# Masked attention of a second transformer stack: the copy of a unit's values out of PSUM goes from VectorE to ScalarE, and the join of the split maxima goes to the unit's end

## What was changed

`copy_mixed` moves from VectorE's program, where it came after the first bias add of the next unit, to ScalarE's, where it comes after `log_sums` of the same unit; the scale by `neg_lam` is done by the activation's own scale. The join of the split maxima moves from the end of `maxima(n, 1)` to the start of `split_maxima(n)`. Both stay instructions on tiles of the same size.

```diff
 [scalar]
+            def copy_mixed(n):
+                u = UNITS_B[n]
+                act.wait_ge(mixed.sem, mixed.at(layer, K * (n + 1)))
+                if u.get("onto") and n:
+                    act.wait_ge(pooled.sem, pooled.at(layer, pool_steps(n)))
+                out = part_y[:, :] if u.get("onto") else y[:, u["y"], :]
+                scale = M["neg_lam"][:, 0:1] if u.get("half") else 1.0
+                nc.scalar.activation(out, ps[:, 6, :], ACT.Copy, scale=scale).then_inc(copied.sem, 1)
...
                 if n + 1 < U:
                     rows_of_maxima(n + 1)
                     log_sums(n)
+                    copy_mixed(n)
 [vector]
                 last.then_inc(maxed.sem, 1)
-                if step == 1:
-                    dve.wait_ge(maxed.sem, maxed.at(layer, K * n + 2))
-                    nc.vector.tensor_tensor(top[:, :, 2:4], top[:, :, 2:4], top[:, :, 4:6], ALU.max).then_inc(joined.sem, 1)
             def split_maxima(n):
+                dve.wait_ge(maxed.sem, maxed.at(layer, K * n + 2))
+                nc.vector.tensor_tensor(top[:, :, 2:4], top[:, :, 2:4], top[:, :, 4:6], ALU.max).then_inc(joined.sem, 1)
                 dve.wait_ge(maxed.sem, maxed.at(layer, K * (n + 1)))
                 dve.wait_ge(joined.sem, joined.at(layer, n + 1))
...
-            def copy_mixed(n):
-                u = UNITS_B[n]
-                dve.wait_ge(mixed.sem, mixed.at(layer, K * (n + 1)))
-                if u.get("onto") and n:
-                    dve.wait_ge(pooled.sem, pooled.at(layer, pool_steps(n)))
-                out = part_y[:, :] if u.get("onto") else y[:, u["y"], :]
-                if u.get("half"):
-                    ins = nc.vector.tensor_scalar(out, ps[:, 6, :], M["neg_lam"][:, 0:1], None, ALU.mult)
-                else:
-                    ins = nc.vector.tensor_copy(out, ps[:, 6, :])
-                ins.then_inc(copied.sem, 1)
...
                 add_bias(n, 0)
                 if n == 0:
                     compressed(1)
-                else:
-                    copy_mixed(n - 1)
                 if n == 8:
                     scale_differential(0)
                 if following:
                     maxima(n + 1, 1)
```

## The program it belongs to

```python
def _masked_softmax(logits, mask):
    s = jnp.where(mask, logits, NEG_INF_2)
    m = jnp.max(s, axis=-1, keepdims=True)
    e = jnp.where(mask, jnp.exp(s - m), 0.0)
    return e / jnp.maximum(jnp.sum(e, axis=-1, keepdims=True), TINY)

# second_block, per layer: 4 heads of 64 in each group, 512 queries and keys
o_mb = moba_attention(mb_q, mb_k, mb_v, bias_moba)            # softmax(q k + bias) v
o_ns = g[0] * o_cmp + g[1] * o_slc + g[2] * o_win             # nsa: three gated branches
w    = p[:, :, 0] - lam * p[:, :, 1]                          # differential: two softmaxes
o_df = jnp.einsum('bhqk,bhkd->bhqd', w, v)
mixed = jnp.concatenate([o_sb, o_mb, o_ns, o_df], axis=-1)
x = x + mixed @ w_out[layer]
```

## Where the time went without the edit

| | |
|---|---|
| time, median of 3 runs | 2991.28 us (2985.55 to 2999.12) |
| the profiled execution's own time | 2981.94 us |
| its span in the trace | 2980.2 us |
| TensorE (PE) busy | 2866.4 us (96%) |
| VectorE (DVE) busy | 1425.5 us (48%) |
| ScalarE (ACT) busy | 1062.9 us (36%) |
| GpSimd (POOL) busy | 220.8 us (7%) |
| mean granted TensorE clock | 0.973 of full speed |

### Profiler output for the unedited kernel

The page is one execution under the profiler, slowest core; times in us unless marked ns, Lnnn a source line. Parts: engine busy times, 40 slices in busy tenths (PEclk is TensorE's granted clock), DMA queues, the critical chain, the costliest instruction groups (busy, mean ns, idle before and its releaser), DMA issues. The chain is left out here.

```text
span 2980.2 us, 46483 instructions
## 1 busy us (share of the span) xinstructions
PE 2866.4 (96%) x18586; PEld 2455.7 (82%) x18586; DVE 1425.5 (48%) x2295; ACT 1062.9 (36%) x1478; POOL 220.8 (7%) x206
## 2 busy tenths in 40 slices
PE   8999999999999999999999989999999988999998
PEld 7986899999997789999887546788888754678886
DVE  3743477741673267782333554433433365443342
ACT  3244433322334443332233333432323333342232
POOL 0001300001000220001000022000010002200001
PEclk9989999999998999999999899999999988999999
DMA  3200322222220132223232001222232200122223
GB/s 125 98 29 20 131 85 86 92 88 86 77 85 15 43 122 98 85 76 104 84 137 98 29 1 57 85 98 89 95 104 96 96 29 1 57 85 99 94 91 111
DMA packets 44784, 237.04 MB, mean 80 GB/s; under 512 B 4894, under 2 KB 14750, under 8 KB 21872
## 3 DMA queue, kind: packets, MB, share of 16 engines
q1 hardware_dynamic: 34976, 222.09, 21.4%
q10 hardware_dynamic: 9680, 13.17, 1.3%
HBM read 233.09 MB, written 11.59 MB: 82 GB/s over the span
## 5 line engine op out<-in xcount | busy, mean ns | idle before, releaser
L161 PE MATMUL psum<-u_up_a_hi,w_a_hi 128*128 128x264 f32 x1408 | 376.2, 287 | 5.4 <-DVE u_up_a_lo L1895 5.0
L162 PE MATMUL psum<-u_up_a_lo,w_a_hi 128*128 128x264 f32 x1408 | 373.1, 285 | 0.0
L152 DVE TENSOR_TENSOR w_mlp_b_lo<-ring,w_mlp_b_hi 128x1024 fp32r<-128x1024 f32 x128 | 156.9, 1226 | 329.7 <-ACT w_mlp_b_hi L145 329.7
L164 PE MATMUL psum<-u_up_a_hi,w_a_lo 128*128 128x264 f32 x1408 | 286.1, 284 | 0.0
L152 DVE TENSOR_TENSOR w_a_lo<-ring,w_a_hi 128x1024 fp32r<-128x1024 f32 (+1 forms) x154 | 187.1, 1216 | 206.7 <-ACT w_a_hi L145 204.2
L161 PEld LDWEIGHTS psum<-u_up_a_hi,w_a_hi 128*128 128x128 f32 x1408 | 265.1, 188 | 13.2 <-DVE u_up_a_lo L1895 9.7
L145 ACT ACTIVATE w_a_hi<-ring 128x1024 fp32r<-128x1024 f32 (+1 forms) x154 | 161.6, 1051 | 295.2 <-PE psum L164 294.0
L162 PEld LDWEIGHTS psum<-u_up_a_lo,w_a_hi 128*128 128x128 f32 x1408 | 264.7, 188 | 0.1
L145 ACT ACTIVATE w_mlp_b_hi<-ring 128x1024 fp32r<-128x1024 f32 x128 | 135.9, 1062 | 300.0 <-PE psum L164 299.3
L164 PEld LDWEIGHTS psum<-u_up_a_hi,w_a_lo 128*128 128x128 f32 x1408 | 219.4, 189 | 0.0
L161 PE MATMUL psum<-u_up_b_hi,w_mlp_b_hi 128*128 128x512 f32 x512 | 199.6, 390 | 1.0 <-DVE u_up_b_lo L502 1.0
(11 more groups left out here) (457 smaller groups left out, 6481.7 us busy)
## 6 DMA issues: line engine op xcount, KB each, us to landing
ring<-in_wup SPq DMA_DIRECT2D x44, 1024.0 KB, 4.9
ring<-in_wup_b SPq DMA_DIRECT2D x32, 1024.0 KB, 4.8
ring<-in_wdown_b SPq DMA_DIRECT2D x32, 1024.0 KB, 4.8
ring<-in_win SPq DMA_DIRECT2D x22, 1024.0 KB, 4.9
ring<-in_wdown SPq DMA_DIRECT2D x32, 704.0 KB, 4.1
ring<-in_win_b SPq DMA_DIRECT2D x12, 1024.0 KB, 4.8
near_copies<-near_rows ACTq DMA_DIRECT2D x2, 4608.0 KB
ring<-in_wout SPq DMA_DIRECT2D x8, 1024.0 KB, 4.9
```

The lines of the kernel that those rows point to most:

```text
L152: nc.vector.tensor_tensor(W["lo"][:, buf, 0:n], W["tiles"][:, slot, at:at + n], W["hi"][:, buf, 0:n].bitcast(F32), ALU.subtract).then_inc( ...
L161: nc.tensor.matmul(out[c], a_hi, b_hi, start=start, stop=False)
L162: nc.tensor.matmul(out[c], a_hi, b_lo, start=False, stop=False)
L164: mm = nc.tensor.matmul(out[c], a_lo, b_hi, start=False, stop=stop)
```

## Forecast, written ahead of the run

TensorE was taken to set the pace in attention units, waiting at their starts for VectorE and ScalarE. Savings of 16 us of waiting plus 6 us of clock, from 2991.28 us, gave 2969 us, range 2953 to 2985.

## Measured

The edit saved 1.0% of the run time.

The changed kernel takes 2962.51 us (2957.56 to 2968.34) against 2991.28 us: ratio 0.9897, 95% interval 0.9868 to 0.9926, so some 29 us less (medians of five runs each; a ratio is estimated from all runs and can differ a little from the quotient of two medians). The range of the prediction holds it.

The account below looks back on a forecast made before the run.

Parts of the forecast that it names:

- The chain ahead of the second exponential paces TensorE: At each attention unit's start TensorE waits for VectorE and ScalarE; in the unit shown, 1.02 us for the second exponential.
- GpSimd seems to hold the join: End of step 1 of the maxima: the 0.79 us join ends with GpSimd's operation, and can take 0.16 us.
- Copy and join both leave the chain, 0.68 + 0.79 us: On VectorE ahead of the bias add for the second exponential: removing both leaves about 1.4 us less there.
- 0.9 us of waiting saved in each of 18 units, 16 us: TensorE's stalls at unit starts: up to 1.42 us can go, 0.9 us taken as mean, 16 us over 18 unit ends.
- 6 us from the clock: Granted clock, 0.72 in the unit shown: full clock returns up to 3 us there; a few such units add 6 us.
- Some 0.1 us stays lost, since ScalarE's copy stands ahead of the first exponential: Unit start: ScalarE's copy, about 0.60 us, would end at 1750.89 us, ahead of the first exponential, losing some 0.1 us.
- way to the other side: Copy and join delays, 0.3 us times 18, plus lower clock in four more units, 3 us each; slower by over 0.5%: 0.04.
- The join at the unit's end costs 0.2 us, mostly hidden: At the unit's end, its new place, the join costs about 0.2 us, mostly hidden behind matmuls.

## Looking back

### Why the prediction was right

It forecast 2969 us; the kernel takes 2962.51 us against 2991.28 us, ratio 0.9897 (0.9868 to 0.9926). A unit below is the attention of two heads, ten to a layer, numbered from 0.

The main cause: before, a VectorE operation that joins four maxima per row stood ahead of the bias add that feeds the second exponential of each unit, and it could not run while GpSimd multiplied the finished unit's values. It took 790 ns in the median, and in units 1 to 6 of both layers it ended each time within 0.03 us after GpSimd's operation (1727.77 and 1727.76 us in unit 3), and TensorE waited for the exponential behind it. With the join alone moved to the unit's end, where GpSimd is nearly always idle, it took 159 ns, the ratio was 0.9928 (0.9900 to 0.9957), and units 1 to 6 of both layers lost 21.30 of the change's 24.29 us. What held it is its second SBUF input: in its old place but as a reduction with one SBUF input, it took 161 to 164 ns beside the same GpSimd operation, and the kernel had the ratio 0.9929 (0.9907 to 0.9950); the bias add, a two-input operation like the join but with one input in PSUM, isn't held there either (0.69 us). The Trainium skill, "SBUF — State Buffer", section "Who interferes with whom", says that a VectorE instruction with two SBUF inputs contends with a GpSimd instruction that reads SBUF, and that the later of the two is blocked until the first is done, while an instruction with one SBUF input outside the two-port modes doesn't contend. By that rule the join is held and the reduction isn't; the traces agree, 0.79 against 0.16 us.

Point by point:

- *The chain ahead of the second exponential paces TensorE.* Right. In unit 5 of the first layer the wait for it fell from 1.02 to 0.18 us.
- *GpSimd seems to hold the join.* Right, and now shown by the run in which the join has one SBUF input and stays in its place (0.16 us).
- *Copy and join both leave the chain, 0.68 + 0.79 us.* This step was wrong in being a sum. With the copy alone moved, units 1 to 4 of the first layer took 16.58, 13.39, 13.43 and 12.00 us against 16.69, 13.33, 13.41 and 12.00: next to nothing. With the copy gone VectorE stood idle there for 0.28 to 0.46 us until TensorE's scores for the maxima were there, so the join came only 0.04 to 0.21 us less behind the start of GpSimd's operation; and it still ended with that operation, whose start ScalarE sets and not the copy. That kernel's ratio of 0.9934 (0.9911 to 0.9957) comes from units 5 and 6, where VectorE waited for no scores and the join got ahead of GpSimd by 0.1 us and took 0.16 us. The copy's own worth, once the join is out of the way, is 24.29 - 21.30 = 3.0 us over both layers.
- *0.9 us of waiting saved in each of 18 units, 16 us.* The size for one unit was right, the count was not. In the seven windows among units 1 to 6 whose clock was 1.00 before and after, the gain was 0.60 to 1.36 us, 0.87 us in the mean. But units 7 and 8 gained none: in the first layer unit 7 took 15.44 us before and 15.43 after (its join had taken only 0.17 us), unit 8 17.15 and 17.19 us (TensorE was busy for 16.04 of them); unit 9, from its start to its last group of matmuls with the values, took 10.09 us in both. Twelve units at 0.87 us are 10.4 us.
- *6 us from the clock.* Too small. The rest of the 24.29 us, about 14 us, came in units 1 and 5 of both layers and 6 of the second, whose granted clock rose from between 0.69 and 0.90 to 1.00 (2.4 GHz throughout). In unit 5 before, it fell to 1.2 GHz after 7.61 us in which TensorE had stood idle for 2.07 us. This split is an estimate: it takes the waiting in those units to be that of the others. The low clock came only with a held join, though not with every one: among units 1 to 6 in the six traces, 20 had a join held ahead of the second exponential (12 in the kernel before, 8 with the copy alone moved) and seven of these a clock below 1.00; of the 52 others none had. With the copy alone moved, unit 1 kept its held join (1.00 us), its clock of 0.90 and its 16.58 us, and unit 5 lost the hold and came to full clock and 11.04 us. What a unit pays is seen in one group of eight matmuls with the values, which took 2.83 us in unit 5 before, at 1.2 GHz, and 1.51 us in unit 5 after, at 2.4 GHz.
- *Some 0.1 us stays lost, since ScalarE's copy stands ahead of the first exponential.* Not seen: in unit 5 that exponential starts 0.53 us after its bias add in both kernels. The prediction's way to the other side, near 3008 us, charged 0.3 us to each unit for this and for a later turn of the maxima; of the latter the trace shows one wait of TensorE, 0.2 us, in units 0 to 8 of both layers.
- *The join at the unit's end costs 0.2 us, mostly hidden.* Right in size (158 ns); as the kernel with the join in place and the copy moved (0.9879, 0.9842 to 0.9915) is not clearly apart from the change (0.9897), a cost of the new place can't be told from the noise.

Two terms were thus off in opposite directions (16 us of waiting for about 10, 6 us of clock for about 14), and that their sum, 22 us, came out near the measured 29 is in part luck. Some 4.5 of the 29 us lie outside these units or in the scatter between executions; the traces don't place them.

What stays open: unit 7, in which the clock in these traces lies anywhere from 0.64 to 1.00 and the length from 15.43 to 21.96 us, with no order by kernel. It is the largest scatter between executions in this stretch. Why the clock falls there was not tried.

### What to carry to other kernels

A short VectorE operation with a long and varying duration, which ends with a GpSimd operation, may be a wait, and one that the list of waits did not show here: look at its number of SBUF inputs, and either give it one (a reduction over a packed tile, an operand from PSUM) or put it where GpSimd is idle. Work taken away ahead of such an operation gains nothing while the end of the hold is set elsewhere, or while its engine would then wait for something else, so gains of two pieces in one chain are not added before one knows what ends the later one. A wait of a microsecond on TensorE can cost several, if its clock falls behind it: in unit 5 the waits fell from 2.07 to 0.76 us, and the unit by 4.23 us.

### What the runs showed of the hardware

The hold lasts until GpSimd's operation ends or doesn't come at all, by the order of arrival. With the copy alone moved to ScalarE, the same join took 0.16 us when it came 0.10 us ahead of GpSimd's operation, and 0.83 to 1.01 us in units 1 to 4 of the same execution, when it came 0.29 to 0.46 us behind. The bias add of 512 columns, with one input in PSUM and one in SBUF, took 0.69 us where it started 0.19 us into such a GpSimd operation of 1.27 us (the join with one input just ahead of it): it was not held. ScalarE's copy of 128x512 out of PSUM took 592 ns where VectorE's took 681 ns; with a scale read from a column of SBUF it was 682 against 742 ns. The Trainium skill, "ScalarE: Activation LUTs", section "What ACT_TABLE_LOAD costs", gives about 93 ns for each operand that is read from a column; the trace agrees with 682 - 592 = 90 ns.
